# Moving a modulated RMSNorm out of a projection's input: scale * x goes in, shift @ W times the std closes each tile

## The chip, the cores and the metric

The kernel runs on the 8 NeuronCores of one Trainium2 chip, each core with 128 of the 1024 tokens as its own queries; keys and values of all tokens are computed on every core. The metric is the device time in microseconds of the slowest core. Lower is better.

## What is computed

One encoder layer over x (1024 tokens x 1024), fp32:

```python
mod = silu(c) @ w_ada + b_ada
shift, scale, gate = split(mod, 3)
h = rmsnorm(x, norm_gain) * (1 + scale) + shift
qa, ka, va, ga, qb, kb, vb, gb = split(h @ w_in)
# A: window of +-128 tokens, 8 query heads, 2 kv heads, with a sink; B: 4 heads of differential attention, all tokens
# q and k of both: RMSNorm per head of 64, then rotary positions
y = concat(A * silu(ga), B * silu(gb)) @ w_out
return x + gate * y
```

rmsnorm(x, g) is x / sqrt(mean(x^2) + eps) * g with eps 1e-6.

## The kernel before

Tokens are held in eight slots of 128, rotated so that a core's own tokens are slot 1. Slots 0 to 3 are the first half (`h_a`), 4 to 7 the second (`h_b`). The model width of 1024 is cut into eight blocks k of 128 rows. Every operand of the big products is split into a rounded high part and a low part, and a product is three matmuls (high x high, high x low, low x high: `three_products`, L415 to L417).

A block of `PROJ` is one projection tile (128 tokens x 512 columns, one PSUM bank): K and V of branch B for each slot, A (keys and values of branch A for slots 0 to 2), and Q of the own slot. The first `N_FIRST` = 7 of them (K0 to K3, V0 to V2) run together: the outer loop goes over k, and in each step all seven tiles take their three matmuls of block k as it arrives. After them come V3, A (L507 to L509), K4 to K7, V4, V5, Q, V6, V7, one after the other, with transposes (`turn`, L520) of the rotated keys in between; then the attention and the own projections (QA, gates; L583).

What feeds step k of the first seven:

- SyncE (SP) issues all loads in one order: x in quarters, then for each k the modulation weights of that block (1 MB, shift and scale together, three slots) and W of K and V (0.5 MB, `w_raw`, two slots; a slot is free when GpSimd's split has read it).
- VectorE computes scale and shift of block k as products with silu(c) summed along the row (`sum_scale` L1020, `sum_shift` L1034), then `scaled`: x * scale * 1/rms (L1053, into `xt`), and after ScalarE has written the high part with the shift as bias (`high_h`, L757) the low part of h (`low_h`, L1064).
- ScalarE also writes W's high part (`split_w`, L744, L745) and the squares of x (L733); GpSimd writes W's low part (`split_low_w`, L1396) and, in between, the angles of the rotary tables.

1/rms of the first half must be ready before the first step: squares, their sum over the width by matmuls with ones (L421), a square root and a reciprocal (L1013) on whole rows. silu(c) is spread over the partitions by matmuls (L429) as well, and block 0 of the modulation is summed on TensorE (L448). For the second half, 1/rms comes from L469 and L476, and the second half of h is made on VectorE and ScalarE while TensorE computes V3 and A.

Behind the projections of a K tile: squares (ScalarE), `sum_heads` (L1114), root, `inverse_heads` (L1120), `norm_heads` (L1128) on VectorE, `rope` on GpSimd (L1482, L1486), `add_rotated` (L1136) on VectorE, `turn` on TensorE, `high_t` and `low_t`. `rot_late`, the odd jobs' buffer in `rope`, lies in `h_a`, so `rope` of job 1 waits until A has been projected. GpSimd also builds the rotary tables (`make_table`, L1445), `wkva_lo` (L1468) and `h_own` (L1512), and multiplies and adds the gate's weights (`sum_gate`, L1497, L1500), whose loads (L365) SP issues behind `w_qb`, `w_qa`, `w_ga`, `w_gb` and `w_o` (L371 to L382).

## Time and profile before

| | |
|---|---|
| runs, us | 251.6, 259.26, 254.04; median 254.04 |
| profiled execution | 254.52 us, span 252.6 us on its slowest core (core 7) |
| spans of the other cores | 237.7 to 248.6 us |
| TensorE, matmuls | 213.8 us busy, 85% |
| VectorE | 167.4 us, 66% |
| GpSimd | 155.5 us, 62% |
| ScalarE | 96.6 us, 38% |
| HBM | 35.89 MB read, mean 144 GB/s |

Busy shares are means over stages with different limits. In the rows PE is TensorE's matmuls, DVE VectorE, ACT ScalarE, POOL GpSimd, SP SyncE. An fp32 matmul shows as two records. Ends of matmuls are modelled; starts are not. Times count from the start of the span.

### The profile page before, as it was taken

To read this page: it belongs to the slowest core of one execution; us is meant where nothing else is said; L and a number is where in the kernel's file an instruction comes from. 1 tells how busy PE (TensorE), PEld (TensorE's weight loads), DVE (VectorE), ACT (ScalarE), POOL (GpSimd) and SP (SyncE) were. 2 spreads that over 40 slices of the span, in tenths; PEclk is the share of its full clock that TensorE was granted. 3 is DMA by queue.
4 is the path that set the end of the run, shared out by engine and by line. 5 is a ranking of instruction groups with operands and counts; after the bars stand their busy time and mean duration, and the time that the engine had idled before them with its cause. 6 is when DMAs were issued, how large, how long until landed. Compare 5 with 4: busy or idle time off the path is not lost.

```text
span 252.6 us, 2752 instructions; the slowest of 8 cores (237.7 to 252.6 us)
## 1 busy us (share of the span) xinstructions
PE 213.8 (85%) x967; PEld 160.7 (64%) x967; DVE 167.4 (66%) x247; ACT 96.6 (38%) x167; POOL 155.5 (62%) x132
## 2 busy tenths in 40 slices
PE   0697877888489999599999999989899289998595
PEld 0646666666367898488886586447667066586594
DVE  2438999989976999976562132179696406499604
ACT  2453242641285353233321111265556306675100
POOL 0847799558699716779487964440599592847100
PEclk9997799999799999799999999999999755899779
DMA  5997996999600002000095285999332570000002
GB/s 121 297 332 265 284 319 159 301 309 310 254 1 3 0 3 84 0 0 0 0 265 153 83 226 228 298 314 308 135 112 88 160 298 0 3 0 0 0 0 83
DMA packets 8222, 36.58 MB, mean 145 GB/s; under 512 B 1169, under 2 KB 1809, under 8 KB 6290
## 3 DMA queue, kind: packets, MB, share of 16 engines
q1 hardware_dynamic: 8210, 36.42, 45.2%
q8 instruction: 7, 0.11, 0.2%
q14 instruction: 5, 0.04, 0.0%
HBM read 35.89 MB, written 0.52 MB: 144 GB/s over the span
## 4 chain that ended last, share of the span: by engine, by line
PE 41%; DVE 24%; DMA 18%; POOL 11%; ACT 2%; issue 2%; SPq 1%; POOLq 0%; ACTq 0%; DVEq 0%
DMA gate_in<-in_w_gate 11%; PE ps L415 6%; PE ps L416 5%; PE ps L417 5%; DVE xt L1053 5%; PE ps L583 5%; DMA ada_raw<-in_ada 5%; PE ps L495 3%; DMA xt<-in_x_t 3%; POOL gate_row L1500 3%; DVE h_b L1064 2%; PE ps L421 2%; POOL gate_in L1497 2%; POOL wk L1396 2%; PE ps L520 2%
## 5 line engine op out<-in xcount | busy, mean ns | idle before, releaser
L1497 POOL TENSOR_TENSOR gate_in<-gate_in,small 128x512 f32<-128x512 f32 x16 | 17.2, 1073 | 21.4 <-DMA gate_in<-in_w_gate 21.2
L415 PE MATMUL ps<-wk,h_a 128*128 128x512 f32 x32 | 14.6, 456 | 11.9 <-DVE h_a L1064 10.2
L1396 POOL TENSOR_TENSOR wk<-w_raw,wk 128x512 fp32r<-128x512 f32 x8 | 13.5, 1690 | 15.5 <-ACT wk L744 15.3
L1500 POOL TENSOR_TENSOR gate_row<-gate_row,gate_in 128x512 f32<-128x512 f32 x16 | 21.6, 1348 | 1.3
L1053 DVE SCALAR_TENSOR_TENSOR xt<-xt,small,r_x 128x512 f32<-128x512 f32 (+1 forms) x17 | 20.9, 1240 | 0.2
L757 ACT ACTIVATE h_a<-xt,small 128x512 fp32r<-128x512 f32 (+1 forms) x9 | 6.1, 676 | 28.7 <-DVE small L1043 25.6
L415 PEld LDWEIGHTS ps<-wk,h_a 128*128 128x128 f32 x32 | 6.8, 211 | 15.8 <-DVE h_a L1064 12.7
L1114 DVE TENSOR_REDUCE stat<-sq 128x8 f32<-128x512 f32 (+1 forms) x7 | 4.7, 666 | 17.9 <-ACT sq L795 11.0
L1396 POOL TENSOR_TENSOR wv<-w_raw,wv 128x512 fp32r<-128x512 f32 x8 | 15.3, 1908 | 0.0
L415 PE MATMUL ps<-wk,h_b 128*128 128x512 f32 x32 | 13.6, 424 | 0.0
L416 PE MATMUL ps<-wk,h_a 128*128 128x512 f32 x32 | 13.5, 423 | 0.0
L417 PE MATMUL ps<-wk,h_a 128*128 128x512 f32 x32 | 13.5, 421 | 0.0
L415 PE MATMUL ps<-wv,h_a 128*128 128x512 f32 x32 | 13.5, 421 | 0.0
L415 PE MATMUL ps<-wv,h_b 128*128 128x512 f32 x32 | 13.3, 414 | 0.0
L416 PE MATMUL ps<-wk,h_b 128*128 128x512 f32 x32 | 13.0, 406 | 0.0
L416 PE MATMUL ps<-wv,h_a 128*128 128x512 f32 x32 | 12.9, 404 | 0.0
L417 PE MATMUL ps<-wk,h_b 128*128 128x512 f32 x32 | 12.9, 403 | 0.0
L417 PE MATMUL ps<-wv,h_a 128*128 128x512 f32 x32 | 12.8, 401 | 0.0
L1535 POOL TENSOR_TENSOR w_o_a_lo<-w_o_a,w_o_a_hi 128x1024 fp32r<-128x1024 f32 x4 | 9.5, 2380 | 5.3 <-ACT w_o_a_hi L924 5.3
L1482 POOL TENSOR_TENSOR rot_late<-kn,tab_kb 128x256 f32<-128x256 f32 x8 | 6.7, 862 | 9.5 <-PE ps L509 6.2
L417 PE MATMUL ps<-wv,h_b 128*128 128x512 f32 x32 | 12.5, 391 | 0.0
L416 PE MATMUL ps<-wv,h_b 128*128 128x512 f32 x32 | 12.5, 390 | 0.0
(240 smaller groups left out, 670.1 us busy)
## 6 DMA issues: line engine op xcount, KB each, us to landing
ada_raw<-in_ada SPq DMA_DIRECT2D x6, 1024.0 KB, 10.3
xt<-in_x_t SPq DMA_DIRECT2D x8, 512.0 KB, 9.7
w_raw<-in_w_kv SPq DMA_DIRECT2D x8, 512.0 KB, 7.1
gate_in<-in_w_gate SPq DMA_DIRECT2D x16, 256.0 KB, 3.5
ada_third<-in_ada SPq DMA_DIRECT2D x2, 1024.0 KB, 11.6
w_qb<-in_w_own SPq DMA_DIRECT2D x1, 2048.0 KB, 11.0
w_qa<-in_w_own SPq DMA_DIRECT2D x1, 2048.0 KB, 10.7
w_ga<-in_w_own SPq DMA_DIRECT2D x1, 2048.0 KB, 10.1
```

What stands on the lines that cost most here:

```text
L415: pe.matmul(o, h_of(slot, 0, k), w[:, k, 0, 0:n], start=(k == 0), stop=False)
L416: pe.matmul(o, h_of(slot, 0, k), w[:, k, 1, 0:n], start=False, stop=False)
L417: return pe.matmul(o, h_of(slot, 1, k), w[:, k, 0, 0:n], start=False, stop=(k == NK - 1))
L495: last = pe.matmul(bank[b], h_own[:, k, :], w_qb[:, k, :], start=(k == 0), stop=(k == NK - 1))
L583: last = pe.matmul(bank[7], h_own[:, k, :], w[:, k, :], start=(k == 0), stop=(k == NK - 1))
L757: act.activation((h_a, h_b)[half][:, slots, 0, k, :], xt[:, half, k, tokens].rearrange("p (s t) -> p s t", t=P), ACT.Identity, bias=shift_ ...
L1053: dve.scalar_tensor_tensor(xt[:, half, k, tokens], xt[:, half, k, tokens], scale_a[:, k:k + 1], r_x[:, half, tokens], ALU.mult, ALU.mult). ...
L1396: pool.tensor_tensor(place[:, k, 1, :], w_raw[:, k % 2, half * CW:(half + 1) * CW], place[:, k, 0, :].bitcast(F32), ALU.subtract).then_inc ...
L1482: pool.tensor_tensor(r[:, :, :, here], v[:, :, :, there], sin[:, :, here].unsqueeze(2).broadcast_to([P, slots, n, HD // 2]), ALU.mult).the ...
L1497: pool.tensor_tensor(gate_in[:, n % 2, :], gate_in[:, n % 2, :], silu_c[:, n // 2:n // 2 + 1].broadcast_to([P, CW]), ALU.mult).then_inc(ga ...
L1500: pool.tensor_tensor(gate_row[:, half], gate_row[:, half], gate_in[:, n % 2, :], ALU.add).then_inc(gate_sum, 1)
L1535: pool.tensor_tensor(low, raw, high.bitcast(F32), ALU.subtract).then_inc(wo_lo, 1)
```

## The change

- The projections' input is scale * x alone (scale here with norm_gain in it), split into high and low part by one ScalarE and one VectorE instruction per block and half. 1/rms isn't in it.
- The shift's part is a row per projection, shift @ W. TensorE computes it in fp32 as `shift_rows` (four matmuls of 256 columns with a stationary tile of 32 equal columns, each into another 32 partitions of bank 7) in each step, and for A with eight such matmuls (`shift_rows_a`). Each tile is closed by one more matmul of 64 rows, `shift_product`: the tokens' std (split into parts) times this row. A tile then holds its result times the std.
- K and Q tiles need no 1/rms, as the RMSNorm per head cancels it; the head norm's eps is multiplied by the squared std instead (`var_c`). V tiles are multiplied by 1/rms (`rstd_c`) in their evictions, both parts. `h_own` is multiplied by 1/rms and the shift is added on GpSimd, in three operations instead of one.
- The std of a half comes from `sum_rows` on TensorE and a root on ScalarE, and is turned into columns by `turn_std`. For the first half this happens in steps 6 and 7 instead of ahead of step 0.
- W's low part is computed on VectorE, K and V in one instruction (`low_w`), not on GpSimd; so is `wkva_lo`, now between `shift_rows_a` and A. ScalarE splits W in one instruction per block. W has three slots, scale and shift have three each and are loaded separately.
- c comes from HBM already spread over the partitions, and silu is taken on ScalarE; the spreading matmuls and the TensorE sums of block 0 are gone. Three small loads are issued by ScalarE.
- Six projections run together instead of seven, V2 comes behind them; banks are dealt anew. `rot_late` has a place of its own, and rope of job 1 doesn't wait for A.
- The second half of x is loaded behind all of the modulation's blocks.

```diff
-PROJ = (("K", 0, 0), ("K", 1, 1), ("K", 2, 2), ("K", 3, 3), ("V", 0, 4), ("V", 1, 5), ("V", 2, 6),
-        ("V", 3, 7), ("A", 0, 0), ("K", 4, 4), ("K", 5, 5), ("K", 6, 6), ("K", 7, 2), ("V", 4, 7), ("V", 5, 4),
-        ("Q", OWN, 3), ("V", 6, 5), ("V", 7, 6))
-N_FIRST = 7
+PROJ = (("K", 0, 0), ("K", 1, 1), ("K", 2, 2), ("K", 3, 3), ("V", 0, 4), ("V", 1, 5), ("V", 2, 7),
+        ("V", 3, 4), ("A", 0, 0), ("K", 4, 5), ("K", 5, 6), ("K", 6, 7), ("K", 7, 2), ("V", 4, 4), ("V", 5, 5),
+        ("Q", OWN, 3), ("V", 6, 6), ("V", 7, 4))
+N_FIRST = 6
...
-        rot_late = at(6, "rot_late", [P, CW])
+        rot_late = at(205.5, "rot_late", [P, CW])
...
+            sp.dma_start(silu_rows[:, :], c_rows).then_inc(c_in, 16)
+            scale_load(0)
+            x_load(0, 0)
+            w_load(0)
+            x_after = {1: 1, 3: 2, 4: 3}
+            for k in range(1, NK):
+                scale_load(k)
+                shift_load(k - 1)
+                w_load(k)
...
+            def shift_product(kind, slot, b):
+
+                rows = slice(0, P // 2) if kind == "K" else slice(P // 2, P)
+                pe.wait_ge(r_split, slot // HT + 1)
+                pe.wait_ge(b_set, 4)
+                pe.matmul(bank[b], std_of(rows, slot), b_split[rows, :], start=False, stop=True).then_inc(proj_done, 1)
...
+            def shift_rows(k):
+
+                pe.wait_ge(shift_done, k + 1)
+                for g in range(4):
+                    rows, columns = slice(g * P // 4, (g + 1) * P // 4), slice(g * CW // 2, (g + 1) * CW // 2)
+                    last = pe.matmul(bank[7][rows, 0:CW // 2], shift_tile[:, k, :], w_slot[k % 3][:, columns],
+                                     start=(k == 0), stop=(k == NK - 1), skip_group_check=True)
+                last.then_inc(b_mm, 1)
...
+                pe.wait_ge(h_lo[0], k + 1)
+                pe.wait_ge(w_lo, k + 1)
                 for n, (kind, s, b) in enumerate(PROJ[:N_FIRST]):
+                    if k == 0:
+                        take_for(kind, s, b)
+                    three_products(bank[b], s, wk if kind == "K" else wv, k)
+                    if n == (1 if k == NK - 1 else 3):
+                        shift_rows(k)
+                    if k == NK - 2 and n == 4:
+                        sum_rows(0)
                     if k == NK - 1 and n == 3:
+                        turn_std(0)
+            for kind, s, b in PROJ[:N_FIRST]:
+                shift_product(kind, s, b)
...
+            project(6)
+            sum_rows(1)
             project(7)
+            shift_rows_a()
             keys_values_a()
+            turn_std(1)
...
+                act.activation((h_a, h_b)[half][:, :, 0, k, :], xt[:, half, k, :].rearrange("p (s t) -> p s t", t=P),
+                               ACT.Copy, scale=scale_a[:, k:k + 1]).then_inc(h_hi[half], 1)
...
+                act.wait_ge(x_rstd, s // HT + 1)
+                act.activation(v_of(s)[:, :, 0, :], heads(bank[BANK["V", s]], HB), ACT.Copy,
+                               scale=rstd_c[:, s:s + 1]).then_inc(v_hi, 1)
...
+            def low_w(k):
+                dve.wait_ge(w_hi, k + 1)
+                dve.tensor_tensor(w_kv_split[:, :, k, 1, :], w_slot[k % 3].rearrange("p (a c) -> p a c", a=2),
+                                  w_kv_split[:, :, k, 0, :].bitcast(F32), ALU.subtract).then_inc(w_lo, 1)
...
+            for k in range(NK):
+                sum_scale(k)
+                if k:
+                    sum_shift(k - 1)
                 low_h(0, k)
+                low_w(k)
+                if k in (3, 5, 6):
+                    add_squares(0, {3: 1, 5: 2, 6: 3}[k])
...
+            low_std(0)
+            dve.reciprocal(rstd_own[:, :], std_rows[:, 0, OWN * P:(OWN + 1) * P]).then_inc(own_rstd, 1)
+            std_columns(0)
+            dve.wait_ge(b_rounded, 1)
+            dve.wait_ge(zero_set, 2)
+            for g in range(4):
+                rows = slice(g * P // 4, (g + 1) * P // 4)
+                dve.scalar_tensor_tensor(b_split[rows, g % 2 * CW // 2:(g % 2 + 1) * CW // 2], bank[7][rows, 0:CW // 2],
+                                         const("pick")[rows, 0:1], b_high[rows, :].bitcast(F32), ALU.mult, ALU.add
+                                         ).then_inc(b_set, 1)
...
+            for k in range(4):
                 low_h(1, k)
-                if k + 4 < NK:
-                    scaled(1, k + 4)
-                if k == 3:
-                    low_v(0)
-            low_v(1)
-            low_v(2)
-            norm_heads(2, bank[2])
-            add_rotated(0)
+            add_rotated(1)
+            dve.wait_ge(kva_hi_done, 1)
+            dve.wait_ge(ba_mm, 1)
+            dve.tensor_tensor(wkva_lo[:, :, :], wkva_raw[:, :, :], wkva_hi[:, :, :].bitcast(F32), ALU.subtract
+                              ).then_inc(kva_lo_done, 1)
+            dve.wait_ge(ba_rounded, 1)
+            dve.scalar_tensor_tensor(ba_split[0:P // 4, :], bank[6][0:P // 4, 0:4 * HD], const("pick")[0:P // 4, 0:1],
+                                     b_high[0:P // 4, :].bitcast(F32), ALU.mult, ALU.add).then_inc(ba_set, 1)
+            for k in range(4, NK):
+                low_h(1, k)
+            low_v(3)
+            add_rotated(2)
+            add_rotated(3)
+            std_columns(1)
...
                     pool.tensor_tensor(h_own[:, :, :], h_a[:, OWN, 0, :, :].bitcast(F32),
-                                       h_a[:, OWN, 1, :, :].bitcast(F32), ALU.add).then_inc(h_own_done, 1)
+                                       h_a[:, OWN, 1, :, :].bitcast(F32), ALU.add).then_inc(own_step, 1)
+                    pool.wait_ge(own_rstd, 1)
+                    pool.wait_ge(own_step, 1)
+                    pool.tensor_tensor(h_own[:, :, :], h_own[:, :, :],
+                                       rstd_own[:, :].unsqueeze(1).broadcast_to([P, NK, P]), ALU.mult
+                                       ).then_inc(own_step, 1)
+                    pool.wait_ge(shift_done, NK)
+                    pool.wait_ge(own_step, 2)
+                    pool.tensor_tensor(h_own[:, :, :], h_own[:, :, :],
+                                       shift_tile[:, :, 0:1].broadcast_to([P, NK, P]), ALU.add).then_inc(h_own_done, 1)
```

`low_std`, `std_columns`, `sum_rows` and `turn_std` in full are short: a 128x512 difference; a copy, a product and a reciprocal of 4 columns; two fp32 matmuls of 512 columns over ones; four fp32 matmuls of one column.

## Rows read from the trace of the kernel before

**Rows 1.** The page, chain of work that ended last, by engine:

```profile
PE 41%; DVE 24%; DMA 18%; POOL 11%; ACT 2%; issue 2%; SPq 1%; POOLq 0%; ACTq 0%; DVEq 0%
```

**Rows 2.** The chain in order of time: start us, us, what.

```profile
162.34 16.98 DMA gate_in<-in_w_gate
```

**Rows 3.** Timeline of PE: start us, us, line, operation, shapes, [idle before <-releaser].

```profile
81.25 0.50 PE L415 MATMUL ps<-wv,h_a 128*128 128x512 f32 x1
...
103.71 1.08 PE L520 MATMUL ps<-cst,kn 128*128 128x128 f32 x4 [2.63 <-DVE kn_ka L1187]
104.45 0.77 PE L415 MATMUL ps<-wk,h_b 128*128 128x512 f32 x1
```

**Rows 4.** Busy time by stretches; last the granted clock, DMA share, GB/s.

```profile
12.00:24.00 12.00, 10.09 (x40) 6.31 (x41) 6.49 (x9) 6.52 (x8) 7.01 (x7) 0.90 0.96 322
24.00:36.00 12.00, 9.57 (x33) 7.35 (x32) 11.90 (x19) 3.48 (x7) 10.12 (x8) 0.81 0.90 263
...
96.00:108.00 12.00, 9.37 (x37) 7.48 (x36) 11.82 (x22) 3.19 (x10) 9.18 (x9) 0.86 0.14 43
```

**Rows 5.** Timeline of PE up to the last of the eight steps.

```profile
12.18 5.84 PE L421 MATMUL ps<-x_sq,ones 128*128 128x512 f32 x6 [1.91 <-DVE x_sq L1008]
...
23.37 0.76 PE L415 MATMUL ps<-wk,h_a 128*128 128x512 f32 x1 [1.73 <-POOL wv L1396]
...
39.59 0.50 PE L415 MATMUL ps<-wk,h_a 128*128 128x512 f32 x1 [1.29 <-DVE h_a L1064]
...
57.66 0.50 PE L415 MATMUL ps<-wk,h_a 128*128 128x512 f32 x1 [1.14 <-DVE h_a L1064]
...
66.39 0.79 PE L415 MATMUL ps<-wk,h_a 128*128 128x512 f32 x1 [3.63 <-DVE h_a L1064]
```

**Rows 6.** Timeline of ACT, squares of x as its quarters land.

```profile
6.73 1.06 ACT L733 ACTIVATE x_sq<-xt 128x1024 f32<-128x1024 f32 x1 [1.69 <-DMA xt<-in_x_t]
...
13.25 1.06 ACT L733 ACTIVATE x_sq<-xt 128x1024 f32<-128x1024 f32 x1 [0.22 <-DMA xt<-in_x_t]
```

**Rows 7.** Timeline of DVE within one step.

```profile
45.58 1.21 DVE L1034 SCALAR_TENSOR_TENSOR ada_raw<-ada_raw,silu_rows 128x1024 f32<-128x1024 f32 x1
...
46.72 0.74 DVE L1053 SCALAR_TENSOR_TENSOR xt<-xt,small,r_x 128x512 f32<-128x512 f32 x1
...
47.64 2.06 DVE L1020 SCALAR_TENSOR_TENSOR ada_third<-ada_third,silu_rows 128x1024 f32<-128x1024 f32 x1
...
49.63 1.76 DVE L1064 SCALAR_TENSOR_TENSOR h_a<-xt,small,h_a 128x512 fp32r<-128x512 f32 x1
```

**Rows 8.** Page, costliest groups: line, operation, count | busy us, mean ns | idle before.

```profile
L1396 POOL TENSOR_TENSOR wk<-w_raw,wk 128x512 fp32r<-128x512 f32 x8 | 13.5, 1690 | 15.5 <-ACT wk L744 15.3
...
L1396 POOL TENSOR_TENSOR wv<-w_raw,wv 128x512 fp32r<-128x512 f32 x8 | 15.3, 1908 | 0.0
```

**Rows 9.** Timeline of POOL: the tables' first and what follows them, ropes, h_own.

```profile
69.64 4.73 POOL L1445 TENSOR_TENSOR tab_kb<-cos_sin,par 128x256 f32<-128x256 f32 x4
...
78.83 4.59 POOL L1468 TENSOR_TENSOR wkva_lo<-wkva_raw,wkva_hi 128x2048 fp32r<-128x2048 f32 x1
...
95.77 2.43 POOL L1482 TENSOR_TENSOR rot_late<-kn,tab_kb 128x256 f32<-128x256 f32 x2 [6.20 <-PE ps L509]
...
114.12 2.72 POOL L1512 TENSOR_TENSOR h_own<-h_a 128x1024 f32<-128x1024 f32 x1
```

**Rows 10.** Timeline of PE: small sums, an fp32 projection, the first scores.

```profile
75.60 1.92 PE L469 MATMUL ps<-ones,x_sq 128*128 128x1 f32 x16 [0.72 <-DVE x_sq L1073]
...
136.65 7.03 PE L495 MATMUL ps<-w_qb,h_own 128*128 128x512 f32 x16
...
161.86 1.08 PE L542 MATMUL ps<-kt_first,q_t 64*128 64x512 f32 x4
...
163.15 0.94 PE L542 MATMUL ps<-kt_second,q_t 64*128 64x512 f32 x4
```

More of the change, by code:

```diff
@@ L416, in three_products @@
                 pe.matmul(o, h_of(slot, 0, k), w[:, k, 1, 0:n], start=False, stop=False)
-                return pe.matmul(o, h_of(slot, 1, k), w[:, k, 0, 0:n], start=False, stop=(k == NK - 1))
-            def add_rows(b, first=False, last=False):
-                return pe.matmul(bank[7], ones[:, :], x_sq[:, b, :], start=first, stop=last)
-            for b in range(2):
-                take(b, silu_set, 1)
+                pe.matmul(o, h_of(slot, 1, k), w[:, k, 0, 0:n], start=False, stop=False)
@@ new lines, in std_of, with sum_rows @@
+            def std_of(rows, slot):
+                return std_split[rows, slot // HT, slot % HT * P:(slot % HT + 1) * P]
+            def shift_product(kind, slot, b):
[3 more added lines that the diff above has]
+                pe.matmul(bank[b], std_of(rows, slot), b_split[rows, :], start=False, stop=True).then_inc(proj_done, 1)
+            def sum_rows(half):
+                take(6, x_std, half + 1)
+                pe.wait_ge(x_summed, 3 * (half + 1))
+                for n in range(2):
+                    last = pe.matmul(bank[6], ones[:, :], x_sq[:, n, :], start=(n == 0), stop=(n == 1))
+                last.then_inc(x_ssq, 1)
@@ new lines, in turn_std @@
+            def turn_std(half):
+                take(6, std_kept, half + 1)
+                pe.wait_ge(x_std, half + 1)
+                for t in range(HT):
+                    last = pe.matmul(bank[6][:, t:t + 1], std_rows[:, half, t * P:(t + 1) * P],
+                                     const("identity")[:, 0:1], start=True, stop=True)
+                last.then_inc(std_turned, 1)
+            def shift_rows(k):
[5 more added lines that the diff above has]
+                last.then_inc(b_mm, 1)
@@ L426, in _, with shift_rows_a @@
+            def shift_rows_a():
+                take(6, ba_set, 1)
+                pe.wait_ge(kva_in, 16)
+                for k in range(NK):
+                    last = pe.matmul(bank[6][0:P // 4, 0:4 * HD], shift_tile[:, k, :], wkva_raw[:, k, :],
+                                     start=(k == 0), stop=(k == NK - 1))
+                last.then_inc(ba_mm, 1)
+            pe.wait_ge(load, 48)
             pe.wait_ge(ones_set, 1)
-            pe.wait_ge(silu_spread, 1)
+            take(7, b_set, 4)
@@ L428, in _ @@
             for k in range(NK):
-                last = pe.matmul(bank[k // 4][:, k % 4 * P:(k % 4 + 1) * P], ones[:, :], silu_diag[:, k, :],
-                                 start=True, stop=True)
-            last.then_inc(silu_mm, 1)
-            take(7, x_std, 1)
-            pe.wait_ge(x_summed, 1)
-            add_rows(0, first=True)
-            pe.wait_ge(x_folded, 3)
-            add_rows(4)
-            pe.wait_ge(x_folded, 4)
-            add_rows(6, last=True).then_inc(x_ssq, 1)
-            take(5, shift_done, 1)
@@ L442, in _ @@
-            take(6, scale_done, 1)
-            pe.wait_ge(setup_act, 1)
-            pe.wait_ge(ada_in[0], 16)
-            first = ada_slot[0].rearrange("p (c a d) -> p c a d", c=NK, a=2)
-            for a in (1, 0):
-                for k in range(NK):
-                    last = pe.matmul(bank[5 + a][:, 0:1], first[:, k, a, :], silu_c[:, k:k + 1], start=(k == 0),
-                                     stop=(k == NK - 1))
-                last.then_inc(mod_first, 1)
-            early = [p for p in PROJ[:N_FIRST] if p[1] < HT // 2]
@@ L508, in keys_values_a @@
                         pe.matmul(o, h_of(s, 0, k), wkva_lo[:, k, :], start=False, stop=False)
-                        last = pe.matmul(o, h_of(s, 1, k), wkva_hi[:, k, :], start=False, stop=(k == NK - 1))
+                        pe.matmul(o, h_of(s, 1, k), wkva_hi[:, k, :], start=False, stop=False)
+                    last = pe.matmul(o, std_of(slice(0, P // 2), s), ba_split[0:P // 2, :], start=False, stop=True)
                 last.then_inc(proj_done, 1)
@@ L761, in _ @@
[L761 to L769 removed]
+                act.wait_ge(x_in[4 * half + k // 2], 16)
+                act.activation((h_a, h_b)[half][:, :, 0, k, :], xt[:, half, k, :].rearrange("p (s t) -> p s t", t=P),
+                               ACT.Copy, scale=scale_a[:, k:k + 1]).then_inc(h_hi[half], 1)
@@ L1208, in _ @@
                     low_t(other)
-                for other in ended[1:]:
-                    add_rotated(other)
             add_rotated(8)
@@ L1609 @@
     shared = {
-        "ada": a(ada),
+        "c_rows": a(rows(a(c)[0])), "ada": a(ada),
         "w_kv": a(np.concatenate([k_b, v_b], axis=1).reshape(NK, P, 2 * CW)),
```

469 lines of the change are left out of this document (203 added, 266 removed).

## The prediction

> **What bounds the kernel now.** I read the chain of waits first, then the busy time by stretches, then the timelines of the stretches that the change touches. TensorE is the largest part of the chain [rows 1], and one long detour, from 162 us, goes through the loads of the gate weights [rows 2]. From 103.71 us to that detour TensorE waits for nothing; ahead of it, it does. So the change gains what it brings forward the matmul that starts at 104.45 us, the first of K5's projection [rows 3]. What follows hangs on TensorE's own events: SP issues w_ga and w_gb when V7's projection is done and w_o's half when QA is done, and the gate loads queue behind them. A shift of K5 therefore passes to the end nearly in full.
>
> Ahead of K5 the time divides like this. The first projection matmul starts at 23.37 us; before it lie the sums of squares over ones (5.84 us) and smaller work on both engines [rows 5]. Eight steps of seven projections follow. A step of 21 matmuls, 0.2275 us apart, needs 4.8 us, yet the step starting at 39.59 and the third behind it at 57.66 lie 6.02 us a step apart, and the next is 8.73 us late; each begins behind VectorE's h_a [rows 5]. VectorE is the limit here, busy 11.9 of 12 us [rows 4]. V3, A and K4 follow, then TensorE idles 2.63 us on kn_ka, and behind that gap its matmuls start 0.43 us apart (the 1.2 GHz level) for some 2.6 us, while the stretch's granted clock is 0.86 [rows 3, 4].
>
> **The change, step by step.** *Start.* The first step needs c's rows, scale 0, the first x and the first W: four loads of half a megabyte. Of the four such x loads of before the first had landed by 6.73 and the fourth by 13.25 us, where ScalarE's squares start [rows 6]. By bytes, 2.1 MB at 310 GB/s (near the stretch's 322 [rows 4]) from about 3.3 us end at 10.1; I take 10.7. W's split on ScalarE is a 128x1024 activation like the squares (1.06 [rows 6]), its low part on VectorE about 1.15. TensorE starts at 13 (bounds 12.3 to 15.5), 10.4 us earlier. The sums taken off TensorE lie inside this.
>
> *A step on VectorE.* Alone, a 128x1024 product with its sum takes 1.21 us and a 128x512 one 0.74, or 0.66 from start to start [rows 7]. A step now holds sum_scale with its column (1.5), sum_shift with the shift tile (1.5), low_h (0.66) and low_w (1.15), together 4.8; the scaling by 1/rms is gone. But GpSimd slows VectorE: the same forms last 2.06 and 1.76 us beside GpSimd's split of W [rows 7]. A step of before has 4.4 us of such work and takes 6, so some 4 us of GpSimd's work cost 1.5. Off GpSimd go its sixteen splits, 28.8 us [rows 8]. The sixteen angle operations of about 1 us stay, and 9.2 us of tables move from 69.64 us [rows 9] into steps 5 to 7, since they need only the gains of step 5. I price the angles at 3 us, the tables at 2.5 (bounds together 0 and 8). With three additions of squares (3.5) and the gains (0.7) the last low_w ends at 13 + 7 x 4.8 + 3.5 + 0.7 + 5.5 = 56.3.
>
> The Trainium skill, SBUF — State Buffer, section Summary: rules for kernel authors, says that when VectorE has two SBUF inputs and GpSimd reads SBUF, the second to issue blocks until the first ends. By it the tables could cost up to their full length, 6.7 us more than I take; the longer instructions of rows 7 agree in kind.
>
> *A step on TensorE.* 18 matmuls make 4.1 us. New are four fp32 matmuls of 256 columns into four groups of 32 partitions. An fp32 matmul is two records; eight of 512 columns took 7.03 us with the last one's tail, so 0.86 each [rows 10], and one of 256 columns 0.43. In turn the four cost 1.71, all together 0.43. The nearest rows are the scores: twelve 64-row matmuls in two row groups, the last record ending at 164.09, start within 1.84 us where eleven spacings of 0.2275 make 2.5 [rows 10]. Groups overlap, but in part. I take 1.07 (each second record behind its first, the groups overlapping) and 0.3 for leaving and entering the full array: twice the 0.16 by which a record exceeds its spacing. Step: 5.5 (bounds 4.5 and 6.1). In the first step ten matmuls run at 1.2 GHz, as at 24 us, so it takes 7.5. TensorE alone would start the last step at 13 + 7.5 + 6 x 5.5 + 1.7 (row sums) = 55.2.
>
> The Trainium skill speaks on both sides. TensorEngine Tiling (Array Packing), section Tiling Modes, says that changing the tiling mode drains TensorE; TensorE: Matmul & The Clock Gate, Part 3, says that matmuls in different column groups run together. By the first a step is 6.1 or more, by the second 4.5.
>
> *A step on the DMA queues.* Scale, shift and W of a step are 1.57 MB. Up to the last W 15.05 MB must arrive; at 300 to 322 GB/s [rows 4] that is 50 to 53.5 us, and with the two splits 52.3 to 55.8. The three limits lie close together; VectorE's is last, 56.3.
>
> *Closing.* From 56.3: two projections, the shift rows, two more, the turned std (0.96, half of the 1.92 us for eight such sums [rows 10]), two more: 63. But b_split waits for the turned std (62), std_columns (0.8) and four small evictions (1.7): 64.5; six products of 0.23 follow. Six projections are complete at 65.9. Before, V2 was among the first seven; its 24 matmuls (5.46) off V3's start, 81.25 [rows 3], leave 75.8. So far 9.9 us are won.
>
> *From there to K5.* Before: 104.45 less 75.8, 28.7 us. After: V2 5.7, the second half's row sums 1.7, V3 5.7, eight shift matmuls for A 3.4. Then TensorE waits: VectorE may write wkva_lo only when these have read the raw tile (same memory): 2.3 us for 128x2048, then ba_split 0.4, and 0.5 of latencies, 3.2. A takes 9.0 and 1.2 more at 1.2 GHz, as behind the 2.63 us gap; turned std 1.0; K4 5.7. Sum 36.6. The gap before K5 goes: kn_ka is normed some 5 us behind A, and turned std and K4 last 6.7. If it stays it costs 2.6. K5 starts at 102.5, 2.0 earlier.
>
> *Behind K5.* The slow matmuls of the old gap are saved (1.0); seven shift products cost 1.6. h_own becomes three GpSimd operations of up to 2.72 us each ahead of K5's rope [rows 9]. Rope 1 of before waited 6.20 us for A's projection, because rot_late lay in h_a [rows 9]; now ropes 1 to 3 run beside V3 and A. I cost h_own at nothing; uncovered it is 1 to 4 us. Total: 2.0 + 1.0 - 1.6 = 1.4 us. The profiled execution took 254.5 us (span 252.6); 253.1 is left. The median shown is 254.0, 0.5 lower, so the forecast is 252.6, taken as 252.5.
>
> **Rivals.** *The steps are cheap* (0.27). VectorE hardly meets GpSimd and the groups of 32 run together: the last step starts with its W at 52.5, 3.8 us earlier, the closing saves 0.6, and VectorE, being ahead, shortens the wait before A by 1: 247. For it: most of GpSimd's work leaves the stretch. Against: three limits within 4 us of each other.
> *The narrow matmuls are dear* (0.15), the one on the other side. Loads of 32 fp32 columns and drains make TensorE's step 6.9 us; the last starts at 13 + 8.9 + 6 x 6.9 + 1.7 = 65, 8.7 later: 261. It decides from about 6.6 us a step. For it: nothing in the trace has this shape. Against: the scores' overlap.
> *The wait before A grows* (0.08). VectorE is behind with low_h and rotations when it should write wkva_lo, and A runs at 1.2 GHz throughout (8 more): with some 3 us of wait to the 3.2, up to 261; from 6.5 us more it is slower by 2%.
> *Little changes* (0.50): the terms as above, 249 to 257.5.
>
> **How the numbers follow.** The forecast is the last case, 252.5, with its own range 249 to 257.5. Faster by over 2% (below 249) is the first rival, 0.27; slower by over 2% the two others, 0.23; within 2%, about what a measurement of this kernel can tell from no change, 0.50. The range for 8 in 10 reaches into both sides: 246 to 259.5.
>
> **What would show it.** The first K0 matmul at 13 us; step starts 5 to 6.5 us apart, each behind VectorE's low part of W (if TensorE has no wait at a step, its own step was mis-sized); the time from the first to behind the last of the four narrow matmuls, 1.4 with its drains against 0.43 or 1.71; sum_scale 1.2 us in the middle steps and longer beside the tables; six projections complete at 65.9; a wait of some 3 us on ba_split ahead of A; none before K5, at 102.5. I am wrong if loads bound the steps, if VectorE needs above 6 us a step beyond the angles, or if the tail behind K5 does not follow it.

## The result: slower by 3%, and the profile after

The changed kernel took 260.44 us (median of 5 runs, 259.36 to 261.11) against 254.04 (5 runs, 251.47 to 259.26): a ratio of 1.032, interval 1.026 to 1.038. The forecast was 252.5 and its range ended at 259.5. The profiled execution took 259.36 us, its span is 257.5 us on core 6; the medians of the two dies' spans are 254.4 and 256.0 us, before 246.6 and 247.8. The ratio and all times of the runs below leave out executions in which one die took over 1% longer than the other at a lower granted clock, or which were over 1.5% above the fastest; of the kernel before's 16 in the last comparison these are 14.

The page, chain of work that ended last by engine, answers to [rows 1]:

```profile
PE 45%; DVE 26%; DMA 19%; POOL 5%; issue 2%; ACT 1%; SPq 1%; POOLq 0%
```

GpSimd's share fell from 11% to 5%, as its splits of W are gone; TensorE's grew.

Timeline of VectorE and ScalarE at the start; the last row is TensorE's first matmul, which answers to the 23.37 of [rows 5]:

```profile
10.11 0.17 DVE L1035 TENSOR_SCALAR par<-par 128x8 f32<-128x8 f32 x1 [8.29 <-DMA cst<-in_consts]
...
10.44 1.23 DVE L1041 SCALAR_TENSOR_TENSOR scale_slot<-scale_slot,silu_rows 128x1024 f32<-128x1024 f32 x1
...
12.01 0.72 ACT L780 ACTIVATE h_a<-xt,small 128x512 fp32r<-128x512 f32 x1 [1.70 <-DVE small L1044]
...
13.76 1.06 ACT L770 ACTIVATE w_kv_split<-w_slot 128x1024 fp32r<-128x1024 f32 x1 [1.02 <-DMA w_slot<-in_w_kv]
...
14.85 1.23 DVE L1067 TENSOR_TENSOR w_kv_split<-w_slot,w_kv_split 128x1024 fp32r<-128x1024 f32 x1 [1.32 <-ACT w_kv_split L770]
...
16.22 0.77 PE L424 MATMUL ps<-w_kv_split,h_a 128*128 128x512 f32 x1 [16.22 <-DVE w_kv_split L1067]
```

TensorE starts 7.2 us earlier than before, not the forecast 10.4. VectorE sits until 10.11 us for the small constants, and W lands at 13.7, not 10.7. Only the core shown waits for W. On the seven others W's split follows ScalarE's part of h with no wait, and the first matmul comes 5.0 us behind the constants' landing (9.9 to 11.4 us), at 14.87 to 16.38.

Timeline of TensorE, the narrow matmuls of shift @ W in steps 0, 1, 5 and 6:

```profile
20.61 0.64 PE L460 MATMUL ps<-w_slot,shift_tile 128*32 128x256 f32 x8
21.17 0.50 PE L424 MATMUL ps<-w_kv_split,h_a 128*128 128x512 f32 x1
...
25.63 0.64 PE L460 MATMUL ps<-w_slot,shift_tile 128*32 128x256 f32 x8
...
50.61 0.64 PE L460 MATMUL ps<-w_slot,shift_tile 128*32 128x256 f32 x8 [2.00 <-DVE shift_tile L1053]
...
57.94 0.64 PE L460 MATMUL ps<-w_slot,shift_tile 128*32 128x256 f32 x8 [1.38 <-DVE shift_tile L1053]
```

The eight records of the four groups take 0.56 us from start to the next matmul. In steps 2 to 6 TensorE waits inside its step for VectorE's shift tile (0.33 to 2.00 us), and ahead of step 6 for W's low part as well (0.74).

The closing products, A, and K5 (timeline of TensorE; answers to [rows 3]):

```profile
68.77 1.20 PE L436 MATMUL ps<-b_split,std_split 64*128 64x512 f32 x6 [1.04 <-DVE b_split L1122]
...
83.41 0.49 PE L436 MATMUL ps<-b_split,std_split 64*128 64x512 f32 x1
83.83 3.64 PE L469 MATMUL ps<-wkva_raw,shift_tile 128*32 128x256 f32 x16
90.62 0.36 PE L521 MATMUL ps<-wkva_hi,h_a 128*128 128x256 f32 x1 [3.15 <-DVE ba_split L1192]
...
102.20 1.05 PE L451 MATMUL ps<-cst,std_rows 128*128 128x1 f32 x8
...
109.21 0.66 PE L535 MATMUL ps<-cst,kn 128*128 128x128 f32 x4
109.62 0.47 PE L424 MATMUL ps<-w_kv_split,h_b 128*128 128x512 f32 x1
```

The 2.63 us gap ahead of K5 is gone, and 3.15 us ahead of A have come in its place. K5 starts at 109.62, 5.2 us later than before, though six projections were complete at 70.0, 5.8 earlier than the comparable 75.8. So 11 us are lost between there and K5. Of these 6.1 are V2, which before was among the first seven (the forecast had 5.7 for it, and 7.9 for the whole loss). The granted clock of the stretch with the wait, answering to the third of [rows 4]:

```profile
84.00:96.00 12.00, 8.85 (x45) 6.68 (x44) 12.00 (x13) 2.26 (x4) 8.05 (x5) 0.86 0.01 1
```

Last, a closing product among full-array matmuls, QA, and the gate loads in the chain, which answers to [rows 2]:

```profile
136.23 0.39 PE L426 MATMUL ps<-w_kv_split,h_b 128*128 128x512 f32 x1
136.54 0.49 PE L436 MATMUL ps<-b_split,std_split 64*128 64x512 f32 x1
136.97 0.50 PE L424 MATMUL ps<-w_kv_split,h_b 128*128 128x512 f32 x1
137.31 0.40 PE L425 MATMUL ps<-w_kv_split,h_b 128*128 128x512 f32 x1
...
163.15 7.13 PE L602 MATMUL ps<-w_qa,h_own 128*128 128x512 f32 x16
```

```profile
170.68 16.35 DMA gate_in<-in_w_gate
```

QA starts at 163.15 (before 154.91 in this view; the chain of before, which the forecast went by, has 155.07), and the detour through the gate loads begins 8.3 us later than before. Of these 8 us the profiled span shows only 4.9, as the core shown of before, core 7, stood 4 us above the next. Over the eight cores QA starts 7.8 us later in the mean and the span is 7.6 us longer.

### The profile page after: what moved, and what is told of

Read it like the earlier page. It is cut to its first block, busy times and chain, and to the rows that moved or that the text cites. A ratio compares the mean times of both kernels' runs of the same rounds, so it can differ in the third digit from the quotient of the medians.

```text
span 257.5 us, 2890 instructions; the slowest of 8 cores (249.0 to 257.5 us)
## 1 busy us (share of the span) xinstructions
PE 217.8 (85%) x1018; PEld 155.3 (60%) x1018; DVE 162.1 (63%) x256; ACT 96.0 (37%) x165; POOL 136.6 (53%) x116
## 4 chain that ended last, share of the span: by engine, by line
PE 45%; DVE 26%; DMA 19%; POOL 5%; issue 2%; ACT 1%; SPq 1%; POOLq 0%
DMA gate_in<-in_w_gate 11%; DMA w_slot<-in_w_kv 9%; PE ps L424 7%; PE ps L426 6%; PE ps L425 6%; PE ps L602 4%; DVE scale_slot L1041 3%; PE ps L505 3%; POOL gate_row L1502 2%; POOL gate_in L1499 2%; DVE shift_slot L1050 2%; DVE w_kv_split L1067 2%; DVE h_b L1060 2%; PE ps L535 2%; DVE x_sq L1075 2%
## 5 line engine op out<-in xcount | busy, mean ns | idle before, releaser
L424 PE MATMUL ps<-w_kv_split,h_a 128*128 128x512 f32 x64 | 28.1, 439 | 17.1 <-DVE w_kv_split L1067 17.0
L424 PEld LDWEIGHTS ps<-w_kv_split,h_a 128*128 128x128 f32 x64 | 12.4, 193 | 24.6 <-issue 22.5
L424 PE MATMUL ps<-w_kv_split,h_b 128*128 128x512 f32 x64 | 26.7, 417 | 0.0
L426 PE MATMUL ps<-w_kv_split,h_a 128*128 128x512 f32 x64 | 25.6, 399 | 0.0
L425 PE MATMUL ps<-w_kv_split,h_a 128*128 128x512 f32 x64 | 25.5, 399 | 0.0
L426 PE MATMUL ps<-w_kv_split,h_b 128*128 128x512 f32 x64 | 25.1, 392 | 0.0
L425 PE MATMUL ps<-w_kv_split,h_b 128*128 128x512 f32 x64 | 25.0, 390 | 0.0
L1484 POOL TENSOR_TENSOR rot<-kn,tab_kb 128x256 f32<-128x256 f32 x8 | 6.6, 842 | 18.2 <-DVE kn L1143 18.2
L780 ACT ACTIVATE h_a<-xt,small 128x512 fp32r<-128x512 f32 x8 | 5.8, 723 | 26.0 <-DVE small L1044 26.0
L426 PEld LDWEIGHTS ps<-w_kv_split,h_a 128*128 128x128 f32 x64 | 12.3, 192 | 2.9
L425 PEld LDWEIGHTS ps<-w_kv_split,h_a 128*128 128x128 f32 x64 | 12.5, 195 | 2.6 <-issue 0.5
L424 PEld LDWEIGHTS ps<-w_kv_split,h_b 128*128 128x128 f32 x64 | 12.0, 188 | 2.8 <-issue 0.7
L426 PEld LDWEIGHTS ps<-w_kv_split,h_b 128*128 128x128 f32 x64 | 12.0, 188 | 2.8
L425 PEld LDWEIGHTS ps<-w_kv_split,h_b 128*128 128x128 f32 x64 | 12.1, 189 | 2.4 <-issue 0.2
L1462 POOL TENSOR_TENSOR tab_kb<-cos_sin,par 128x256 f32<-128x256 f32 x4 | 5.1, 1296 | 15.4 <-DVE par L1113 15.4
L1067 DVE TENSOR_TENSOR w_kv_split<-w_slot,w_kv_split 128x1024 fp32r<-128x1024 f32 x8 | 10.9, 1366 | 1.7 <-ACT w_kv_split L770 1.7
L1488 POOL TENSOR_TENSOR kn<-kn,tab_kb 128x512 f32<-128x512 f32 x8 | 11.3, 1412 | 0.6
L1041 DVE SCALAR_TENSOR_TENSOR scale_slot<-scale_slot,silu_rows 128x1024 f32<-128x1024 f32 x8 | 11.2, 1400 | 0.6 <-DMA scale_slot<-in_ada 0.6
## 6 DMA issues: line engine op xcount, KB each, us to landing
gate_in<-in_w_gate SPq DMA_DIRECT2D x16, 256.0 KB, 3.4
w_qb<-in_w_own SPq DMA_DIRECT2D x1, 2048.0 KB, 10.4
w_qa<-in_w_own SPq DMA_DIRECT2D x1, 2048.0 KB, 10.1
```

The lines of the kernel that those rows point to most:

```text
L424: pe.matmul(o, h_of(slot, 0, k), w[:, k, 0, 0:n], start=(k == 0), stop=False)
L425: pe.matmul(o, h_of(slot, 0, k), w[:, k, 1, 0:n], start=False, stop=False)
L426: pe.matmul(o, h_of(slot, 1, k), w[:, k, 0, 0:n], start=False, stop=False)
L1041: dve.scalar_tensor_tensor(w, w, 1.0, silu_rows[:, :], ALU.mult, ALU.mult, accum_out=mod_sum[:, 8 + k:9 + k]).then_inc(scale_sum, 1)
L1067: dve.tensor_tensor(w_kv_split[:, :, k, 1, :], w_slot[k % 3].rearrange("p (a c) -> p a c", a=2), w_kv_split[:, :, k, 0, :].bitcast(F32), A ...
L1484: pool.tensor_tensor(r[:, :, :, here], v[:, :, :, there], sin[:, :, here].unsqueeze(2).broadcast_to([P, slots, n, HD // 2]), ALU.mult).the ...
```

## The experiments

Each run is an edit of the changed kernel, and each was timed beside the kernel before. The first four runs shared one chip, where the kernel before took 253.0 and 256.1 us, the last six another, where it took 252.85 to 253.13. Each time rests on few executions, so what follows is read from the traces, and a time decides only where an interval is given. Cores of one execution differ by several microseconds; rows are of its slowest core, and where that core is not typical the others are named.

### What sets the start

```diff
# e1: the three small loads go first on SP (ScalarE issued them)
+            sp.dma_start(pos_i, positions).then_inc(load, 16)
+            sp.dma_start(par[:, 0:PARAM_LOADS[1]], ...)
+            sp.dma_start(cst[:, 0:CONST_LOADS[1]], ...)
             sp.dma_start(silu_rows[:, :], c_rows).then_inc(c_in, 16)
# e5: everything behind the first four loads waits
+            sp.wait_ge(w_in[0], 16)
             for k in range(1, NK):
                 scale_load(k)
# e10: both
```

> The changed kernel, with its three small loads (positions, first parameters, constants) issued by SP ahead of all large ones, not by ScalarE beside them. Theory (the late constants hold VectorE's first instruction to 10.1 us and with it the first projection matmul to 16.2): first K0 matmul at 13 to 13.5 us, the last step starts 2.5 to 3 us earlier, QA ends 2.5 to 3 us earlier, ratio to the kernel before 1.020 (from 1.032). Rival (the steps are bound by loads or by the waits of the queue on W's slots, and the start is absorbed): first matmul earlier, last step within 1 us of 59.9, ratio 1.03.

Measured: 261.55 to 263.49 us. VectorE no longer waited for the constants, but scale 0 landed at 9.9 us and W at 14.9, and the first matmul came at 17.77. On the other cores it came at 14.86 to 16.72, as without the edit. So the expected 13 to 13.5 was missed on all eight.

> The changed kernel, with one wait added on SP: scale 1 and everything behind it is issued only when the first W has landed. If the first matmul comes at 16.2 us instead of the 13 of the prediction because the first four loads share the DMA engines with those queued behind them, then the first four land by about 10.7 us, W's split no longer waits for its load, and the first matmul starts at 13 to 14 us; the second step then starts later than now (its scale is issued at about 10.7 and lands at 14 to 15), and the last step starts about where it did (59.9 us) or 1 us later, so that the kernel gains nothing (within 1 us of the changed kernel). The rival: what is queued behind does not matter, and the first four simply take until 13.5 us; then the first matmul stays at 16 us or later, and everything behind it moves later by 2 to 4 us.

Measured: 262.63 to 265.79 us (the changed kernel beside it 260.2 and 261.54). The first matmul stayed at 16.20 us, and the six closing products came at 72.74 instead of 68.77, which is the expected rival. VectorE's first row, and busy time by stretches, the first 14 us (last columns: DMA share, GB/s):

```profile
11.22 0.17 DVE L1036 TENSOR_SCALAR par<-par 128x8 f32<-128x8 f32 x1 [9.40 <-DMA cst<-in_consts]
```

```profile
2.00:12.00 10.00, 0.00 (x0) 0.00 (x0) 0.74 (x3) 2.55 (x3) 0.25 (x1) 1.00 0.75 220
12.00:14.00 2.00, 0.00 (x0) 0.00 (x0) 1.18 (x4) 0.87 (x2) 1.91 (x2) 1.00 0.00 0
```

Alone on the queues, the first 2.2 MB moved at 220 GB/s and were there by 12.1 us; then nothing moved. The engines were in the chain that had begun at 11.22, when the constants had landed, and ended 5.0 us later. The expected 13 to 14 us didn't come, because the start hangs on the constants and not on W.

> The changed kernel with both edits of the start: the three small loads are issued first on SP (as in e1_small_first), and everything behind the first W waits for it (as in e5_hold_later_loads). In e5 all first loads had landed by about 11.5 us, and the first matmul came 5.0 us behind the small loads' wait, through sum_scale, its column, h's high and low part and W's low part (1.2 + 0.3 + 0.7 + 0.8 + 1.2 us and latencies). If that chain behind the small loads is what makes 16.2 of the predicted 13, VectorE starts sum_scale at 8 to 9.5 us here, W's split starts as its load lands (11.5 to 12.5), and the first matmul comes at 14.0 to 15.0 us. The rival: the loads are only dealt anew, W lands later by what the small ones took, and the first matmul stays at 16 or later, as in e1 (17.8) and e5 (16.2).

Measured: 266.3 us (a single execution), first matmul at 16.70. Timeline of VectorE, and the stretch from 2 to 14 us:

```profile
5.33 0.17 DVE L1036 TENSOR_SCALAR par<-par 128x8 f32<-128x8 f32 x1 [3.50 <-DMA cst<-in_consts]
...
11.70 1.45 DVE L1042 SCALAR_TENSOR_TENSOR scale_slot<-scale_slot,silu_rows 128x1024 f32<-128x1024 f32 x1 [6.00 <-DMA scale_slot<-in_ada]
```

```profile
2.00:14.00 12.00, 0.00 (x0) 0.00 (x0) 2.07 (x5) 1.67 (x4) 7.47 (x9) 1.00 0.71 183
```

Here scale 0 itself was late, at 11.7 us, the mean rate 183 GB/s. From VectorE's first work behind its wait to the first matmul, the changed kernel, e1, e5 and e10 need 6.1, 7.9, 5.0 and 5.0 us on the cores shown: 5.0 where W has landed by then, more where W is late.

These are the slowest cores. First matmul on all eight:

| kernel | earliest | median | latest |
|---|---|---|---|
| changed kernel | 14.87 | 15.9 | 16.38 |
| e1 | 14.86 | 16.0 | 17.77 |
| e5 | 14.92 | 15.7 | 16.64 |
| e10 | 14.72 | 15.2 | 16.70 |

So e10 reached its expected 14 to 15 us on two cores and missed it by under 0.6 on four more, and no run reached 13. What sets the start is the landing of what the chain needs first (the constants, or scale 0 where they go first), at 9 to 12 us, and the chain of 5.0 us behind it. Moving the small loads ahead makes the large ones late in exchange; holding back the later loads wins little.

### Where the low parts of W and the tables are made

```diff
# e4: GpSimd makes W's low parts again, one instruction a block, between its angles; VectorE doesn't
-                low_w(k)
# e6: the tables wait until the last low part of W is written
             pool.wait_ge(gains, 3)
+            pool.wait_ge(w_lo, NK)
```

> The changed kernel, with W's low parts on GpSimd again, one 128x1024 instruction per block between the angle operations; all else as changed. Theory (VectorE's 1.15 us per step is worth it, since GpSimd's split lasts 2.4 us and blocks VectorE's two-input operations): steps of 5.5 to 6.2 us, the last start at 59 to 63 us, ratio 1.03 to 1.045. Rival (moving the low parts to VectorE is what made the changed kernel slower, VectorE being the limit of the steps): steps 4.8 us apart, the last start near 54, ratio 1.01.

Measured: 268.7 to 270.85 us. TensorE started at 26.19 us, its last narrow matmuls were at 72.56 (63.21 in the changed kernel) and QA at 173.56:

```profile
23.22 2.82 POOL L1467 TENSOR_TENSOR w_kv_split<-w_slot,w_kv_split 128x1024 fp32r<-128x1024 f32 x1
```

GpSimd reaches it behind nine of its angle operations (11.28 to 23.14 us) and needs 2.82 us where VectorE needs 1.23. In this order the old place of the low parts costs the start 10 us; another order of the angles was not tried. Nor do the steps get much shorter: from the first matmul to the last narrow ones are 46.4 us, in the changed kernel 47.0, where the rival had 4.8 us a step. So the move to VectorE is not what makes the changed kernel slower.

> The changed kernel, with one wait added on GpSimd: the rotary tables are made only when VectorE has written the last low part of W (59.7 us), not from 47.3 us. They took 14.7 us of GpSimd beside steps 6 and 7. The prediction's price for their contention is 2.5 us on VectorE's chain: then the last low_w ends at 57.2 instead of 59.7 us, the six projections are complete at 67.5 instead of 70.0, and the tables shift their contention behind the last step, where b_split and low_h of the second half could be up to 1 us longer. By the rule of exclusion (up to the tables' full length) the last low_w would come up to 5 us earlier. The rival: VectorE's stretches there are paced by the loads of scale, shift and W, whose waits (0.6 us each) grow by what the contention leaves; then the last low_w stays within 0.7 us of 59.7.

Measured: 265.93 us (a single execution; its slowest core, which the rows show, ran at a granted clock of 0.935 in the mean, and the seven others took 248.0 to 257.2). Timeline of VectorE, the wait for scale 5, sum_scale of step 6 and low_w of step 7, first in the changed kernel, then in e6:

```profile
39.48 1.22 DVE L1041 SCALAR_TENSOR_TENSOR scale_slot<-scale_slot,silu_rows 128x1024 f32<-128x1024 f32 x1 [0.64 <-DMA scale_slot<-in_ada]
...
47.05 1.22 DVE L1041 SCALAR_TENSOR_TENSOR scale_slot<-scale_slot,silu_rows 128x1024 f32<-128x1024 f32 x1
...
50.47 1.28 DVE L1060 SCALAR_TENSOR_TENSOR h_a<-xt,small,h_a 128x512 fp32r<-128x512 f32 x1
51.68 1.75 DVE L1067 TENSOR_TENSOR w_kv_split<-w_slot,w_kv_split 128x1024 fp32r<-128x1024 f32 x1
...
58.47 1.27 DVE L1067 TENSOR_TENSOR w_kv_split<-w_slot,w_kv_split 128x1024 fp32r<-128x1024 f32 x1
```

```profile
41.78 1.23 DVE L1041 SCALAR_TENSOR_TENSOR scale_slot<-scale_slot,silu_rows 128x1024 f32<-128x1024 f32 x1 [1.93 <-DMA scale_slot<-in_ada]
...
49.50 1.22 DVE L1041 SCALAR_TENSOR_TENSOR scale_slot<-scale_slot,silu_rows 128x1024 f32<-128x1024 f32 x1
...
58.94 1.22 DVE L1067 TENSOR_TENSOR w_kv_split<-w_slot,w_kv_split 128x1024 fp32r<-128x1024 f32 x1
```

Between the two starts lie 11.42 us with the tables and 9.44 without: they cost VectorE 2.0 us. The last low_w ended no earlier all the same (60.2 against 59.7), since VectorE had waited longer for scale 5, before the tables begin in either kernel: 1.93 us against 0.64. So of both expectations half held. Over the eight cores the closing products start at 67.5 us in the mean, against 68.1 and 69.0 in the two profiles of the changed kernel, and QA at 161.9 against 162.4 and 163.0: what the tables' 2.0 us are worth at the end is 0.5 to 1.5, less than the cores differ by. The tables themselves took 14.7 us beside VectorE's steps and 7.2 behind them, where VectorE has pauses (but is not idle): GpSimd lost at least 7.5 us where VectorE lost 2.0.

### What a closing product costs

```diff
# e2: closing products over all 128 rows of both operands
-                rows = slice(0, P // 2) if kind == "K" else slice(P // 2, P)
+                rows = slice(0, P)
```

> The changed kernel, with every closing product over all 128 rows and not over 64 (so that K's and V's shift rows are both added; this run computes something else in that part and is read for its time only). Theory (a 64-row matmul between full-array ones costs 0.57 us in place of 0.23 because the array is drained on both sides): ten single products save 0.34 each, three of A's too, so QA ends 3.5 to 4.5 us earlier, ratio 1.016. Rival (the product waits for something else, and the cost is in the stop of the group or in std_split's load): each product still costs 0.5 us and the ratio stays 1.03.

Measured: 258.54 us (a single execution; this kernel adds K's and V's rows to every tile, so its result is another). Timeline of TensorE around the same product as above:

```profile
135.98 0.39 PE L426 MATMUL ps<-w_kv_split,h_b 128*128 128x512 f32 x1
136.21 0.39 PE L436 MATMUL ps<-b_split,std_split 128*128 128x512 f32 x1
136.43 0.39 PE L424 MATMUL ps<-w_kv_split,h_b 128*128 128x512 f32 x1
```

The product now costs one spacing, 0.23 us. With 64 rows the tile between two products, 115.75 to 122.71, took 6.96 us where the same tile takes 6.62 here, so each product cost 0.57. From the first closing product to QA are 90.25 us against 94.38 (on the eight cores 88.8 to 91.4 against 92.9 to 95.4): 4.1 us for thirteen tiles and groups, 0.32 each. The Trainium skill, TensorEngine Tiling (Array Packing), section Tiling Modes, says that changing the tiling mode drains TensorE. The trace agrees: the 0.34 us more that a 64-row product costs are about twice the 0.16 by which a record exceeds its spacing.

### The wait ahead of A

```diff
# e3: A's shift matmuls inside V3; wkva_lo and ba_split ahead of two more low_h
+                    if n == HT + 3 and k == 2:
+                        shift_rows_a()
-            project(7)
-            shift_rows_a()
+            project(7)
```

> The changed kernel, with A's eight shift matmuls issued inside V3 (after its second block) and VectorE's wkva_lo and ba_split ahead of two of its four low_h. Theory (TensorE idles 3.2 us on ba_split, and the half clock behind the gap costs 1.4 us of A): no wait ahead of A, A in 9.0 to 9.5 us and not 11.6, QA ends 4 to 5 us earlier, ratio 1.014. Rival (VectorE's order only moves the wait, to K4's low_h or to the keys of A): a wait of 2 us or more ahead of A or K5, ratio 1.025 or above.

Measured: 254.97 and 258.15 us. Timeline of TensorE, the product that closes V3, A's first matmul, the turned std behind A, and QA:

```profile
86.97 0.49 PE L436 MATMUL ps<-b_split,std_split 64*128 64x512 f32 x1
87.50 0.36 PE L523 MATMUL ps<-wkva_hi,h_a 128*128 128x256 f32 x1
...
97.59 1.05 PE L451 MATMUL ps<-cst,std_rows 128*128 128x1 f32 x8
...
158.53 6.71 PE L603 MATMUL ps<-w_qa,h_own 128*128 128x512 f32 x15
```

```profile
84.00:96.00 12.00, 11.97 (x80) 10.38 (x79) 12.00 (x13) 3.00 (x5) 7.90 (x5) 1.00 0.00 1
```

No wait stands ahead of A, the granted clock is 1.00 where it was 0.86, and A takes 10.1 us, not 11.6 (9.0 to 9.5 were expected). QA starts 4.6 us earlier, of which 4.4 lie behind the first closing product: 3.15 of wait, the rest of clock. On all eight cores this stretch takes 90.0 us.

### All together

```diff
# e7: e3, and full-array products with K's and V's rows in two tiles, zero elsewhere
-        b_split = at(200, "b_split", [P, CW], F32R)
+        b_split = [at(200, "b_split_k", [P, CW], F32R), at(192, "b_split_v", [P, CW], F32R)]
# e9: e7, e6, and K's closing products wait for K's two evictions alone
-                pe.wait_ge(b_set, 4)
+                pe.wait_ge(b_set, 2 if kind == "K" else 4)
```

> The changed kernel as it is, on the same chip as the others, so that theirs can be set beside it and not only beside the kernel before: 1.03 times the kernel before, as in its own comparison (interval 1.026 to 1.038), first matmul 16.2 to 17.8 us, QA 163 us. If the ratio is below 1.015 here, part of the loss belongs to the chip of that comparison and not to the kernel.

Measured: 260.2 and 261.54 us against 252.88: 1.029 to 1.034, the loss of the first comparison again. First matmul at 16.55, QA at 164.63.

> Two parts together: A's shift matmuls stand inside V3, with wkva_lo and ba_split ahead of four of the second half's low_h (the run e3_bias_a_early), and each closing product stands over all 128 rows, with K's and V's rows of shift @ W in two tiles that are zero elsewhere (V's in the place of the first half's std rows), zeroed on VectorE just ahead of its evictions, 0.3 us once. Apart they brought QA forward by 4.6 us and about 4.1 us (some thirteen tiles and groups at 0.34 us). If both are TensorE's own time they add: QA starts at 163.15 - 4.6 - 4.1 + 0.3, about 154.8 us, a little ahead of the kernel before (155.07). If the end follows TensorE in full the run is at 252, 8 us below the changed kernel; the rival is the one that e3 showed, where only 2.2 of 4.6 us arrived behind the wait on GpSimd's gate sums: then the first gate matmul comes at 207 instead of 203 us and the run is at 255 to 256.

Measured: 253.38 us (a single execution), 7 to 8 us below the changed kernel beside it. From the first closing product to QA are 86.8 us instead of 94.4: the two add up but for 1.1 us. QA starts at 158.23 and not at the expected 154.8; the first closing product comes 2.6 us later than in the first profile of the changed kernel, and its wait for b_split has grown from 1.04 to 1.81. The first gate matmul comes at 207.30 against 213.47 in e8. Over the eight cores QA comes 6.8 us earlier than in e8 and the gate matmul 6.6, so the end followed QA nearly in full. In e3, where the core shown had 2.2 of 4.6 us left at the gate matmul, the means are 3.6 and 2.5; as cores of one execution differ by 5 us from QA to that matmul (44.3 to 49.1 in the changed kernel), the missing part is not shown to be more than that. The first closing products of e7, timeline of TensorE:

```profile
71.41 1.83 PE L435 MATMUL ps<-b_split_k,std_split 128*128 128x512 f32 x4 [1.81 <-DVE b_split_v L1124]
...
73.90 0.63 PE L424 MATMUL ps<-w_kv_split,h_a 128*128 128x512 f32 x1
74.32 0.63 PE L425 MATMUL ps<-w_kv_split,h_a 128*128 128x512 f32 x1
```

Behind the longer wait matmuls start 0.43 us apart (the 1.2 GHz level), which is a part of the missing 1.1 us.

> The run e7_early_and_full with two more edits: the tables are made behind the last low part of W (as in e6_tables_late), and VectorE writes K's rows of shift @ W ahead of the turned std's columns, V's behind them, so that K's closing products wait for two of the four evictions. From e6's rows the tables cost VectorE 2.0 us between sum_scale of step 6 and low_w of step 7 (11.42 us in two profiles of the changed kernel, 9.44 without them); in e7 TensorE waited 1.81 us for b_split ahead of the closing products. If both are on TensorE's path, the six projections are complete some 3 to 3.5 us earlier than e7's 71.4 (at 68), QA starts at 155, level with the kernel before (155.07), and the run takes 250 to 251 where e7 took 253.4: 0.985 to 1.0 times the kernel before. The rival: what VectorE saves in steps 6 and 7 comes back as waits for the loads and for the tables, which then hold the second half's low parts; QA at 158, no change from e7.

Measured: 250.12 to 253.76 us (eight executions) against 252.85 and 253.13. The ratio is 0.996, interval 0.984 to 1.008: no difference to the kernel before can be told. Timeline of TensorE:

```profile
66.01 1.09 PE L435 MATMUL ps<-b_split_k,std_split 128*128 128x512 f32 x4
...
85.67 0.36 PE L522 MATMUL ps<-wkva_hi,h_a 128*128 128x256 f32 x1 [0.67 <-DVE ba_split L1195]
...
152.68 7.11 PE L602 MATMUL ps<-w_qa,h_own 128*128 128x512 f32 x16
```

QA starts 12 us earlier than in e8 and 2.2 earlier than before. Over the eight cores of the profiled executions QA is 2.1 us earlier than before, the first gate matmul 1.0, and the mean spans are 246.5 and 246.6 us: the lead is lost behind QA, and which step loses it is not shown. The two edits that e9 adds to e7 were not run apart. The change is brought to level by four small edits; it wins nothing that a comparison shows.

## Why the prediction was wrong

Two terms of the sum failed: the start, where the small constants and the chain of small operations behind them had no term (13 forecast, 16.2 measured), and the closing products, priced at 0.23 us each where they cost 0.57. The sum put QA at 153.7 us (102.5, the 50.6 of before, and 0.6); it started at 163.15. The 9.4 us between, step by step:

| step | forecast | measured | miss |
|---|---|---|---|
| first K0 matmul | 13 | 16.2 | +3.2 |
| from there to the last low_w's end | 43.3 | 43.5 | +0.2 |
| from there to six projections complete | 9.6 | 10.3 | +0.7 |
| from there to K5 | 36.6 | 39.6 | +3.0 |
| K5 to QA, against before | +0.6 | +2.9 | +2.3 |

*The start* was mis-sized in what it waits for. The sum ended with the last large load, W's split and its low part (2.3 us). But VectorE's first work waits for the constants, 66 KB, which land at 9.9 to 11.4 us, and behind them stand sum_scale, its column, both parts of h and W's low part: 5.0 us. On the core shown that makes 15.1, and W's lateness 1.1 more. The rate was too high as well. I took 310 GB/s for the first 2.1 MB, from a stretch whose queues were full. The rows that I quoted beside it said otherwise: three quarters of x, 1.5 MB, landed between 6.73 and 13.25 us [rows 6], 240 GB/s. e5 and e10 moved their first loads at 220 and 183.

*A step on VectorE* came out right as a sum but not in all its terms: the tables cost 2.0 us (forecast 2.5), and waits of 0.64, 0.59 and 0.40 us for scale, shift and W lie between 39 and 44 us, where the sum had none. These 1.6 us are set off by the tables' 0.5 and by 0.9 of other terms that came out smaller, so that the row misses by 0.2 only is luck. The sign that I named, each step behind W's low part, held for one step; the others wait for the shift tile, a product of the same engine. By the Trainium skill, SBUF — State Buffer, section Summary: rules for kernel authors, where the second to issue blocks, VectorE could have lost the tables' full length. The trace shows the loss falling mostly on GpSimd (7.5 us or more, against 2.0).

*A step on TensorE* was priced at 5.5 us and takes 4.9 where it waits for nothing (the narrow matmuls of steps 1 and 2 start at 26.63 and 31.51 in e8; the changed kernel's 20.61 to 25.63 hold a short wait). The four narrow matmuls cost 0.8, not 1.37. The rival in which they are dear fell. The Trainium skill, TensorE: Matmul & The Clock Gate, Part 3, says that matmuls in different column groups run together; the trace agrees with 0.56 us for the four where one after the other was estimated at 1.71.

*Closing products* are the step that failed behind the steps: "0.23 each" holds only for a full-array matmul. I charged the narrow matmuls for leaving and entering the full array and forgot the same charge for these 64-row ones. They cost 0.57, which is 2.4 us for the seven behind K5, the whole of the last row's 2.3, and with V2, V3, K4 and A's three some 2 us ahead of it. (The Q tile comes from `h_own`, which is normed already, and has no closing product.)

*The wait before A* was forecast at 3.2 and is 3.15, of the cause that was named. Its price for the clock was 1.2 and is 1.4. Most of the rest of the 3.0 is the closing products.

*The gap before K5* went, as forecast, and h_own's three operations on GpSimd (2.38, 2.40 and 2.18 us) delayed no matmul. The end followed QA. That the profiled time missed by 6.3 us and not 9.4 is no merit of the sum: it lies in the cores shown. From QA's start to the end of the span the core shown after needs 94.4 us, the one shown before 97.5.

The result lies on the side of the rivals that end slower, but neither is its cause: the narrow matmuls were cheap, and the wait before A did not grow. (The third rival's own sum, 8 and 3 us on 252.5, makes 263.5 and not 261.) The likeliest case itself was too cheap, nearly all its misses in one direction: the start came behind its upper bound (15.5) on five of eight cores, and the closing products had a price without a bound. The step on VectorE and the wait before A were right in their causes.

## What to carry to other kernels

A small matmul that uses part of the array costs its neighbours' overlap as well: 0.57 us instead of 0.23 here; padding it with zero rows to the full array is faster. The gap of 3.15 us ahead of A was paid twice, once as wait and once in the granted clock behind it (0.86, and 1.00 without the gap), so work that a gap hangs on (wkva_lo behind A's shift matmuls) belongs inside the tile ahead. Price a kernel's start by the landing of the last thing that its first operation needs, small loads too, take it from landings of other first loads and not from the rate of a full queue, and add the whole chain of small operations behind it. And compare all cores before explaining the slowest: here it was the only one that waited for W.

## What was not expected of the hardware

Holding back all other loads hardly made the first ones land earlier. The rate fell from 269 GB/s, with everything queued behind, to 220 with the first four alone (and the small ones). In the mean of eight cores W landed 0.9 us earlier (11.7 against 12.6 us), the constants 0.1 later:

```profile
2.00:12.00 10.00, 0.00 (x0) 0.00 (x0) 1.80 (x5) 2.55 (x3) 1.36 (x1) 1.00 0.91 269
```

The engines' share was 0.75 against 0.91. Part of the difference is that the four had all but landed when the stretch ended: from 2 to 10 us the means are 234 and 264 GB/s. And where VectorE and GpSimd meet, the loss is unequal: the same sixteen table operations last 7.2 us behind VectorE's steps and 14.7 us beside them, and the steps grow by 2.0.
